# Both projections of a two-layer encoder as seven products of halves per pair of column slabs, with the weight sums formed on chip

**Trace summary.** One profiled execution on the slowest core, in us unless ns is written; L12 is line 12 of the kernel. 1 busy time (PEld: TensorE's weight loads), 2 busy tenths in 40 slices (PEclk: granted clock), 3 DMA queues, 4 the chain that ended last, 5 costly groups with the idle time before them and its releaser, 6 DMA issues. The chain is left out here.

```text
span 2769.8 us, 43315 instructions
## 1 busy us (share of the span) xinstructions
PE 2732.1 (99%) x14505; PEld 2447.6 (88%) x14505; DVE 1609.7 (58%) x3865; ACT 1184.4 (43%) x2813; POOL 763.8 (28%) x882
## 2 busy tenths in 40 slices
PE   8999999999999999999999999999999999999999
PEld 7888899988999999988888888999889999999887
DVE  3345644434676677677743465444346767776776
ACT  4322222224565566544542222222246655665443
POOL 0333333320343344300003334333203433443000
PEclk9999999999999999999999999999999999999999
DMA  5356566668544542464524565656774445325535
GB/s 175 106 183 200 180 185 188 181 179 233 142 132 123 128 112 82 177 219 130 197 85 142 176 195 173 200 170 188 191 218 134 117 118 149 101 69 217 192 122 182
DMA packets 436214, 442.52 MB, mean 160 GB/s; under 512 B 97591, under 2 KB 327127, under 8 KB 435996
## 3 DMA queue, kind: packets, MB, share of 16 engines
q1 hardware_dynamic: 435996, 439.77, 53.3%
HBM read 313.91 MB, written 125.75 MB: 159 GB/s over the span
## 5 line engine op out<-in xcount | busy, mean ns | idle before, releaser
L1834 ACT CAST w_hi<-w_raw 128x512 fp32r<-128x512 f32 x640 | 397.0, 622 | 697.8 <-PE bank L1605 430.6
L1603 PE MATMUL bank<-w_hi,act_hi 128*128 128x512 f32 x1728 | 689.2, 399 | 0.0
L2120 DVE TENSOR_TENSOR w_lo<-w_raw,w_hi 128x512 fp32r<-128x512 f32 x640 | 460.1, 722 | 384.9 <-ACT w_hi L1834 383.3
L1605 PE MATMUL bank<-w_hi,act_lo 128*128 128x512 f32 x1728 | 679.0, 393 | 0.0
L1604 PE MATMUL bank<-w_lo,act_hi 128*128 128x512 f32 x1728 | 677.6, 392 | 0.0
L1605 PEld LDWEIGHTS bank<-w_hi,act_lo 128*128 128x128 f32 x1728 | 372.6, 216 | 54.1
L1603 PEld LDWEIGHTS bank<-w_hi,act_hi 128*128 128x128 f32 x1728 | 373.3, 216 | 50.1
L1604 PEld LDWEIGHTS bank<-w_lo,act_hi 128*128 128x128 f32 x1728 | 373.3, 216 | 48.7
L1659 PE MATMUL bank<-act_hi,w_hi 128*128 128x384 f32 x1024 | 349.2, 341 | 0.0
L1661 PE MATMUL bank<-act_hi,w_lo 128*128 128x384 f32 x1024 | 346.3, 338 | 0.0
L1660 PE MATMUL bank<-act_lo,w_hi 128*128 128x384 f32 x1024 | 345.7, 338 | 0.0
(11 more groups left out here) (136 smaller groups left out, 4406.5 us busy)
## 6 DMA issues: line engine op xcount, KB each, us to landing
w_raw<-w_in SPq DMA_DIRECT2D x144, 512.0 KB, 4.8
w_sums<-sum_out SPq DMA_DIRECT2D x32, 1280.0 KB, 6.7
w_raw<-w_sums SPq DMA_DIRECT2D x80, 512.0 KB, 4.0
sum_in<-w_out SPq DMA_DIRECT2D x64, 512.0 KB, 5.6
heads_t<-turned SPq DMA_DIRECT2D x240, 128.0 KB, 2.4
q_t<-heads_t SPq DMA_DIRECT2D x192, 128.0 KB, 2.1
k_t<-keys_t SPq DMA_DIRECT2D x48, 384.0 KB, 5.8
w_raw<-w_out SPq DMA_DIRECT2D x32, 512.0 KB, 3.7
```

Of the source, the lines that this page charges most:

```text
L1603: pe.matmul(acc[t][:], hi, w_hi[:, W_AT[n]:W_AT[n] + SLAB], start=(k == 0), stop=False)
L1605: last = pe.matmul(acc[t][:], lo, w_hi[:, W_AT[n]:W_AT[n] + SLAB], start=False, stop=(k == KC - 1))
L1834: nc.scalar.copy(w_hi[:, W_AT[n]:W_AT[n] + SLAB], w_raw[:, load % W_RAW, j, :]).then_inc(w_hi_done, 1)
L2120: nc.vector.tensor_tensor(w_lo[:, W_AT[n]:W_AT[n] + SLAB], w_raw[:, load % W_RAW, j, :], w_hi[:, W_AT[n]:W_AT[n] + SLAB].bitcast(F32), ALU ...
```

**Old kernel.**

- time, median of 3 runs: 2769.73 us (2763.45 to 2770.7)
- the profiled execution: its span: 2769.8 us
- TensorE (PE) busy: 2732.1 us, 99%
- VectorE (DVE) busy: 1609.7 us, 58%
- ScalarE (ACT) busy: 1184.4 us, 43%
- GpSimd (POOL) busy: 763.8 us, 28%
- DMA: 442.52 MB, mean 160 GB/s
- DMA queue 1, share of 16 engines: 53.3%

**Computes.**

```python
for l in range(DEPTH):                                   # DEPTH = 2
    h = rms_norm(x, ln_g[l])
    proj = einsum('bsd,de->bse', h, w_in[l])             # input projection: q, k, v, gates of three mixers
    qa, ka, va, ga, qb, kb, vb, gb, qc, kc, vc, gc = split(proj)
    ya = window_sink_attention(rms_norm(qa, q_norm_a[l]), rms_norm(ka, k_norm_a[l]), va, sink_a[l], rel_bias)
    yb = global_axial_attention(axial_rope(rms_norm(qb, q_norm_b[l])), axial_rope(rms_norm(kb, k_norm_b[l])), vb)
    yc = dilated_mixture_attention(rms_norm(qc, q_norm_c[l]), rms_norm(kc, k_norm_c[l]), vc, rel_bias)
    mix = concat([ya * silu(ga), yb * silu(gb), yc * silu(gc)])
    x = x + einsum('bse,ed->bsd', mix, w_out[l])         # output projection
```

**Modification.** Six of the nine slabs of the input projection are taken in pairs, (0, 2), (1, 3) and (5, 6). With the halves of the tokens and of the 16 row chunks as rows and columns of A, and the halves of the rows and the two slabs as B, a pair becomes seven products: A11 B11, A12 B21, S1 T1, S2 T2, S3 T3, S4 B22 and A22 V, with four sums S of activations and four sums of weights (T1, T2, T3 and V = B21 - T2). Each product has 8 steps of 9 matmuls (three tiles of 128 tokens), so a pair has 56 steps. The other three slabs are done as before, but half the tokens at a time: 32 steps of 9 matmuls. The output projection takes the same seven products for each of its two pairs of slabs, in place of its old form, with the same number of matmuls.

Products that share a part stay in the same PSUM banks and accumulate; a bank is read seven times per pair and tile. Activations are kept in fp32; the high and low parts of each step's operand (128x384) are made three steps ahead in a ring of four places, high by ScalarE and low by VectorE, as are those of each weight chunk (a chunk for every pair step). GpSimd forms the four weight sums in SBUF, in place in the loaded chunks and in a cache, and one of the activation sums S2; VectorE forms S1, S3 and S4. The sums through DRAM are gone. The norm weights of mixers A and C are applied as a column scale where the turned heads are read, and those of mixer B are multiplied into the rotation tables once per layer; GpSimd's pass over the heads is gone.

```diff
-PRODUCTS = (dict(a=((0, 0),), sign=0, sums=1, b=None, to=(((0, 1), 1), ((1, 1), 1))),
-            dict(a=((1, 0), (0, 0)), sign=-1, sums=3, b=None, to=(((1, 1), 1),)),
-            dict(a=((1, 0), (1, 1)), sign=1, sums=None, b=(0, 0), to=(((1, 0), 1), ((1, 1), -1))),
-            dict(a=((0, 0), (0, 1)), sign=1, sums=None, b=(1, 1), to=(((0, 0), -1), ((0, 1), 1))),
-            dict(a=((0, 0), (1, 1)), sign=1, sums=0, b=None, to=(((0, 0), 1), ((1, 1), 1))),
-            dict(a=((1, 1),), sign=0, sums=2, b=None, to=(((0, 0), 1), ((1, 0), 1))),
-            dict(a=((0, 1), (1, 1)), sign=-1, sums=4, b=None, to=(((0, 0), 1),)))
...
+SLAB_PAIRS = ((0, 2), (1, 3), (5, 6))
+LONE = (4, 7, 8)
...
+PAIR_STEPS = 7 * KH
+UNIT_SLOTS = PAIR_STEPS + 2 * KC
...
+def product_of(s):
+
+    if s < 2 * KH:
+        return 1 + s // KH, s % KH
+    if s < 6 * KH:
+        n, odd = divmod(s - 2 * KH, 2)
+        return ((7 if odd else 6) if n < KH else (4 if odd else 5)), n % KH
+    return 3, s - 6 * KH
...
+BANK_SET = {1: 0, 6: 0, 5: 0, 3: 0, 2: 1, 7: 1, 4: 1}
+FRESH = (1, 2, 7)
+
+EVACS = ((STEP_OF[1, KH - 1], 0, 0, 0, False), (STEP_OF[2, KH - 1], 1, 0, 0, True), (STEP_OF[6, KH - 1], 0, 1, 0, False),
+         (STEP_OF[7, KH - 1], 1, 1, 1, False), (STEP_OF[5, KH - 1], 0, 1, 1, True), (STEP_OF[4, KH - 1], 1, 1, 0, True),
+         (STEP_OF[3, KH - 1], 0, 0, 1, False))
...
+EVAC_SLOTS = ((12, 13, 14), (16, 16, 16), (31, 31, 31), (32, 32, 32), (47, 47, 47), (48, 49, 50), (56, 56, 56))
...
+def lo_by_pool(entry):
+    return False
...
+            def weight_sums(l, pr, stage, j):
+
+                n = l * LOADS + LOAD_AT["12 22" if stage == 0 else "21 22", pr, j]
+                left, right = load_place(n)[:, 0, :], load_place(n)[:, 1, :]
+                kept = cache_of(pr)[:, j, :]
+                done = sums_of_weights(l, pr, j)
+                load_here(pool, n)
+                if stage == 0:
+                    cache_here(pool, l, pr, j)
+                    if pr < IN_PAIRS:
+                        pool.wait_ge(w_lo_done, pair_chunk(l, pr, 1, j) + 1)
+                    nc.gpsimd.tensor_tensor(left, right, left, ALU.subtract).then_inc(t3_made, 1)
+                    pool.wait_ge(t3_made, done)
+                    nc.gpsimd.tensor_tensor(kept, left, kept, ALU.add).then_inc(t2_made, 1)
+                else:
+                    pool.wait_ge(t2_made, done)
+                    nc.gpsimd.tensor_tensor(right, right, kept, ALU.subtract).then_inc(t1_made, 1)
+                    nc.gpsimd.tensor_tensor(left, left, kept, ALU.subtract).then_inc(v_made, 1)
+
+            def second_sum(l, of, j):
+
+                if l == 0 and of == 0:
+                    pool.wait_ge(rows_done, ROW_PIECES)
+                halves_here(pool, l, of, j)
+                sums_read(pool, l, 2, of, j)
+                pool.wait_ge(s1_made, sums_made(l, of, j))
+                out = s_raw[:, 1, j, :]
+                for cols, a, tiles in gathered(j, 0, of == 1):
+                    ins = nc.gpsimd.tensor_tensor(tiled(out[:, cols], tiles), tiled(s_raw[:, 0, j, cols], tiles), a, ALU.subtract)
+                ins.then_inc(s2_made, 1)
...
+                if 10 <= s < 10 + 2 * KH and s % 2 == 0:
+                    weight_sums(l, pr, 0, (s - 10) // 2)
+                if 26 <= s < 26 + 2 * KH and s % 2 == 0:
+                    weight_sums(l, pr, 1, (s - 26) // 2)
...
+            def pair_step(l, pr, s):
+
+                i = ENTRY_AT["pair", pr, s]
+                c = chunk_of(ENTRIES[i])
+                n = l * CHUNKS + c
+                p, j = product_of(s)
+                pe.wait_ge(w_lo_done, n + 1)
+                a_split(pe, l, i)
+                hi, lo = a_place(l, A_NO[i])
+                for t in range(TH):
+                    pair_bank_free(l, pr, s, t)
+                    out = bank[pair_bank(pr, BANK_SET[p], t)][:]
+                    tokens = slice(t * P, (t + 1) * P)
+                    ends = s in EVAC_AT
+                    pe.matmul(out, hi[:, tokens], w_hi[:, W_AT[n]:W_AT[n] + SLAB], start=j == 0 and p in FRESH, stop=False, skip_group_check=True)
+                    pe.matmul(out, hi[:, tokens], w_lo[:, W_AT[n]:W_AT[n] + SLAB], start=False, stop=False, skip_group_check=True)
+                    last = pe.matmul(out, lo[:, tokens], w_hi[:, W_AT[n]:W_AT[n] + SLAB], start=False, stop=ends, skip_group_check=True)
+                    if ends:
+                        last.then_inc(acc_done, 1)
+                if not ends:
+                    last.then_inc(w_used, 1)
...
+            def pair_add(l, u, e, t):
+
+                _, _, g, second, _ = EVACS[e]
+                s, t = SLAB_PAIRS[u][second], g * TH + t
+                order = 1 if s in INTERLEAVED else 0
+                acc_through(dve, l, u, e, t % TH)
+                evacuated(dve, l, u, {1: 0, 4: 3, 5: 2}[e], t % TH)
+                v = raw_tile(s, t)
+                nc.vector.scalar_tensor_tensor(out=v, in0=bank[pair_bank(u, EVACS[e][1], t % TH)][:], scalar=x_stat[:, order, t:t + 1],
+                                               in1=v, op0=ALU.mult, op1=ALU.add).then_inc(acc_added, 1)
...
+                if name == 1:
+                    pairs = zip(gathered(j, 1, mixed_tokens), gathered(KH + j, 1, mixed_tokens))
+                    for (cols, a, tiles), (_, b, _) in pairs:
+                        ins = nc.vector.tensor_tensor(tiled(out[:, cols], tiles), a, b, ALU.add)
+                elif name == 3:
+                    back = gathered(j, 1, mixed_tokens)[0][1]
+                    for cols, a, tiles in gathered(j, 0, mixed_tokens):
+                        b = back if not mixed_tokens else back[:, 0:2, :] if tiles else back[:, 2, :]
+                        ins = nc.vector.tensor_tensor(tiled(out[:, cols], tiles), a, b, ALU.subtract)
+                else:
+                    for cols, a, tiles in gathered(KH + j, 0, mixed_tokens):
+                        ins = nc.vector.tensor_tensor(tiled(out[:, cols], tiles), a, tiled(s_raw[:, 1, j, cols], tiles), ALU.subtract)
+                ins.then_inc(done, 1)
...
-            def sum_weights(l, u, i):
-                if i == 0:
-                    dve.wait_ge(sum_loaded[u % 2], 16 * 2 * (l * SUM_UNITS // 2 + u // 2 + 1))
-                    if l * SUM_UNITS + u > 0:
-                        dve.wait_ge(sums_stored, 16 * (l * SUM_UNITS + u))
-                (k0, n0), (k1, n1), sign = SUMS[i]
-                nc.vector.tensor_tensor(sum_out[:, i, :], sum_in[:, u % 2, k0, 1 - n0, :], sum_in[:, u % 2, k1, 1 - n1, :],
...
+            def a_lo_part(l, i):
+                n = A_NO[i]
+                if lo_by_pool(ENTRIES[i]):
+                    return
+                hi, lo = a_place(l, n)
+                dve.wait_ge(a_hi_done, l * A_LAYER + n + 1)
+                for cols, src, tiles in a_source(l, i):
+                    ins = nc.vector.tensor_tensor(tiled(lo[:, cols], tiles), src, tiled(hi[:, cols], tiles).bitcast(F32), ALU.subtract)
+                ins.then_inc(a_lo_dve, 1)
...
-            def gain(l, s, t):
-                n = HEAD_AT[l, s, t]
-                pool.wait_ge(scaled, n + 1)
-                for kind, mixer, u, m in HEAD_RUNS[s]:
-                    v = y[:, n % Y_SLOTS, u * DH:(u + m) * DH].rearrange("p (h d) -> p h d", d=DH)
-                    g = gains[:, GAIN[kind, mixer], :].unsqueeze(1).broadcast_to([P, m, DH])
-                    ins = nc.gpsimd.tensor_tensor(v, v, g, ALU.mult)
-                ins.then_inc(gained, 1)
...
+                    if column is None:
+                        ins = nc.vector.tensor_tensor(lo, src, hi.bitcast(F32), ALU.subtract)
+                    else:
+                        ins = nc.vector.scalar_tensor_tensor(out=lo, in0=src, scalar=column, in1=hi.bitcast(F32),
+                                                             op0=ALU.mult, op1=ALU.subtract)
```

More of the change, by code:

```diff
@@ L93 @@
+CHUNKS_OUT = OUT_SLOTS
 CHUNKS = CHUNKS_IN + CHUNKS_GATE + CHUNKS_OUT
 OUT0 = CHUNKS_IN + CHUNKS_GATE
[L95 to L125, removed]
@@ new lines, with pair_bank @@
+N_EVAC = len(EVACS)
+IN_COPIES = [e for e, x in enumerate(EVACS) if not x[4]]
+IN_ADDS = [e for e, x in enumerate(EVACS) if x[4]]
+EVAC_SLOTS = ((12, 13, 14), (16, 16, 16), (31, 31, 31), (32, 32, 32), (47, 47, 47), (48, 49, 50), (56, 56, 56))
+BANKS_BEFORE = {STEP_OF[6, 0]: 0, STEP_OF[7, 0]: 1, STEP_OF[5, 0]: 2, STEP_OF[4, 0]: 3, STEP_OF[3, 0]: 4}
+LAST_EVAC = {(0, 0): 1, (0, 1): 5, (1, 1): 4, (1, 0): 6}
+PARITY = (0, 1, 0, 0, 1)
+def pair_bank(pr, which, t):
+    return TH * (PARITY[pr] ^ which) + t
@@ new lines, in lone_order @@
+def lone_order(u):
+    first = 1 - PARITY[u]
+    order = [(k, x) for k in range(KC - 2) for x in (first, 1 - first)]
+    return order + [(k, x) for x in (first, 1 - first) for k in (KC - 2, KC - 1)]
+ENTRIES = []
+for _u in range(IN_PAIRS):
+    ENTRIES += [("pair", _u, s) for s in range(PAIR_STEPS)] + [("lone", _u, k, x) for k, x in lone_order(_u)]
```

(232 more changed lines are left out.)

1411 lines of the change are left out of this document (872 added, 539 removed).

**Outcome.** New time over old: 1.0217, so slower.

The changed kernel takes 2827.66 us (median of 4 runs, 2820.06 to 2833.47) against 2769.94 us (median of 4, 2763.45 to 2770.7) before: a ratio of 1.0217, 95% interval 1.0196 to 1.0238. It is 2% slower, though TensorE runs 432 matmuls fewer.

What follows compares the result with a forecast made beforehand. The prediction took TensorE to bound the kernel where the change acts, in the input projection. From 2770 us it took off 94 us for removed matmuls and added 20 us of waits, giving 2696 us; it predicted 2695 us, 2672 to 2745.

Steps and rivals of the forecast that it cites:

- what the removed matmuls are worth: Input projection: 432 fewer matmuls in all, at 0.219 us each, save 94 us because TensorE is busy throughout there.
- VectorE's own work: VectorE busy some 475 us of a 570 us input projection and about 85% of the output projection, fitting on average.
- the term for waits, 20 us: Pair steps: TensorE's waits for VectorE's peaks and GpSimd's weight sums (4.3 us against 4.0 at pair starts) add 20 us.
- The rival that came true: VectorE and GpSimd slow each other: pair steps take 2.25 us, not 2.0, adding 140 us, 2816 us; slower given 0.09.

**Why the prediction was wrong.**

**The cause, in one number.** The changed kernel forms four weight sums per pair of weight chunks on GpSimd. With these replaced by GpSimd operations that are at least as long but read only 8 columns (the sums are left out), the kernel took 2699 us instead of 2828. VectorE's operations with two SBUF inputs, which make the low parts of weights and activations, stood still while GpSimd read its 512-column operands: 0.68 us alone, up to about 1.78 us behind a weight sum; 0.55 against about 1.65 us for the 384-column ones. In the whole kernel that was about 280 us of VectorE's time. In the pair steps (nine matmuls each, 2.0 us) VectorE had no room for it and became the engine that sets the pace: in a 50 us stretch of a pair it was busy for 49.8 us and TensorE for 44.7.

The Trainium skill, on the page "SBUF — State Buffer", section "Who interferes with whom", says that a VectorE instruction with two SBUF inputs contends with a GpSimd instruction that reads SBUF, and that whichever issues first makes the other wait. The trace agrees for the sums: a VectorE operation that started 0.25 us ahead of GpSimd's kept its 0.68 us, those behind took up to 1.1 us more, GpSimd's sums took 1.28 to 1.31 us with no two-input VectorE operation in flight at their start and 1.60 us as a rule otherwise, and adds with one operand in PSUM kept 0.68 us throughout. It does not agree for every GpSimd operation that reads SBUF: behind powers that read 8 columns and ran for 1.8 us VectorE's operations kept 0.55 and 0.68 us.

**Right: what the removed matmuls are worth.** The prediction took 94 us for 432 matmuls fewer, so 2676 us if nothing waited. With the weight sums cut to 8 columns the kernel took 2677 us (one run). That the two agree to 1 us is in part luck: the kernel before took 2763 us in the same series, so the measured saving is 86 us.

**Right in the main: VectorE's own work.** The prediction put it at 475 us for an input projection and at about 85% of an output projection. With the short-reading GpSimd operations in place of the sums, VectorE was busy for 452 us between 17 and 608 us, the whole first input projection, and for 157 of 220 us, 71%, in the first output projection; some holding by other GpSimd operations is still in both. So the work was not underestimated.

**Wrong: the term for waits, 20 us.** This is the step that failed. It took VectorE's two operations in a step at 0.72 and 0.55 us and looked at GpSimd's work (4.3 us in 4.0 at the start of pairs) by itself, as if the two engines ran apart; their holding each other was left out of the sum. Measured, the waits were 2827.7 - 2677.1 = 151 us: 2827.7 - 2699.3 = 128 us for the holding up, and up to 22 us for sums that came late, which is about what had been set aside for all waits. (By the ratios to the kernel before, timed with each, the 128 us are 125.)

**The rival that came true had only 9 in 100.** "VectorE and GpSimd slow each other" was named as the strongest way to a slower kernel and priced at 0.25 us a pair step, 2816 us in all; 2828 was measured. The mechanism was named rightly, but the price stood on no row: over the 560 pair steps, the 128 us of holding are 0.23 us a step, so it came close by luck. The evidence had been in a row that was read and not followed up. Before the change VectorE's weight sum had a mean of 871 ns where the same operation takes 0.68 us when nothing holds it. The spread of that group between 100 and 500 us was 678/685/1791 ns as minimum, median and maximum: two values, not a general slowness. The change put 320 GpSimd operations with two 512-column operands, 1.3 us each alone and 1.6 us as a rule there, among VectorE's busiest steps. With GpSimd at work for much of a pair, VectorE's 0.72 + 0.55 = 1.27 us a step could not hold.

**Not the cause: the mere amount of VectorE's work.** Moving the same weight sums from GpSimd to VectorE, 221 us of work more on the engine that set the pace, made the kernel 100 us faster, 2728 us, and 1.2% faster than before the change (ratio 0.9879, 0.9852 to 0.9906). Nor was it the late sums: in that run ScalarE waited longer for them, 178 us against 79. But the slack matters: with the sums on GpSimd and VectorE's low part of the activations cut to 8 columns the kernel took 2713 us (one run). It needs both a full VectorE and a reading GpSimd to lose the time.

**What to carry to other kernels.**

GpSimd is no free engine beside a busy VectorE: when the two both read SBUF operands, the time of a GpSimd operation is to be added to VectorE's, up to about 1.1 us for each 512-column operation here, and work put on the engine that sets the pace can be cheaper than the same work beside it (2728 us against 2828 here). Before moving work to GpSimd, look at the minimum, median and maximum of VectorE's two-input groups in the profile: two separate values are the sign. When a prepared chunk serves half as many matmuls, as in seven products of halves, the preparation per matmul doubles, and the engine that does it, 58% busy before, becomes the one to budget.

**What the runs showed of the hardware that was not expected.**

A long GpSimd operation need not hold VectorE: during powers on 128x8 tiles, 1.8 us each on average, VectorE's two-input operations kept their 0.55 and 0.68 us, and so did one of 768 columns (0.96 us) while GpSimd only wrote. What counted was how much GpSimd reads, not how long it runs. Behind a 512-column operation the hold was 1.1 us in most cases (1.79 - 0.68; 1.3 us in one), where that operation alone takes 1.3 us. Its 1.6 us beside a busy VectorE holds GpSimd's own waiting, so a GpSimd row that is longer than its shortest record is a second sign.

A VectorE operation with a single SBUF input, a scalar multiply on 8 columns, was held as well: 0.17 us as a rule, 1.29 us at most, 0.48 us on average over 688. The Trainium skill, on the page "SBUF — State Buffer", section "Who interferes with whom", lists tensor_scalar among the operations that can enter a two-port mode and then contend with GpSimd. This run agrees in that the operation was held; in which mode it ran no run shows.

Waiting also cost TensorE clock. Its mean granted clock was 0.994 before, 0.985 after, and 0.997 with the sums cut short; in the stretch from 1205 to 1275 us it was 0.95, where TensorE was busy for 61.8 of 70 us. There it stood idle for 2.5 us before 1235.7 us, and from 1236.4 to 1239.5 us the granted clock was 0.50, the lower of its two levels (1.2 and 2.4 GHz): matmuls of 512 columns took 0.63 us as a rule, where 0.39 us is their median. An upper estimate from the means: at most (0.997 - 0.985) x 2818 = 34 us of the 151 us of waits came in this way.
